# Backward keys by transposing DMA, state products and the second gating product moved late in the step

## The edit

For supertiles 3 to 14 the transposes and the copy out of PSUM are left out. The SyncE queue loads ktok from the stored qk with a transposing DMA, issued behind the transposing load of the next input. The first state product moves from the first third of the step to behind the q product; the second follows the V product of the second 128 tokens. The second gating product moves behind the k product. VectorE's additions to T, its scaling between them, and ScalarE's copy of the state and its store move late in the step with them.

```diff
--- before.py
+++ after.py
@@ -228,6 +228,17 @@
 
             return qx if q == 1 else qk[:]
 
+        KB0 = 3
+        NKB = NST - 1 - KB0
+
+        def kb_dma(q):
+
+            return KB0 <= q < NST - 1
+
+        def kt_no(q):
+
+            return min(q, KB0)
+
         XD = 4
         NXD = NST - XD
         GATE_S = 4
@@ -345,6 +356,11 @@
         def pr_store(e, j):
             e.wait_ge(d_sg, 2 * j + 2)
             e.dma_start(out=prs[st1(gate_of(j))[1]], in_=flat(prodT)).then_inc(st_pr, 16)
+
+        def load_kb(e, q):
+            e.wait_ge(st_qk, 16 * (q + 1))
+            e.wait_ge(p_kv, n_kv(q - 1))
+            e.dma_start_transpose(out=ktokT, in_=qks[st1(q)[1]][:, KB * D:(KB + 1) * D]).then_inc(ld_kt, 16)
 
         def sp_setup(e):
             e.dma_start(out=scT[:], in_=cT[:, :, :]).then_inc(ld_sc, 16)
@@ -463,9 +479,11 @@
                     sb_store(q, 0)
                 if s + 1 < NST:
                     h_load(s + 1)
+                if kb_dma(q):
+                    load_kb(e, q)
                 if s == NST - 1:
                     load_qk(e, 0)
-                if q < NST:
+                if q < NST and not kb_dma(q):
                     sb_store(q, 1)
                 if GATE_S - 1 <= s < GATE_S + 7:
                     gate_load(s - GATE_S + 1)
@@ -481,6 +499,8 @@
                     fold_store(s - FOLD_S)
                 if FOLD_S - 1 <= s < FOLD_S + 7:
                     fold_load(s - FOLD_S + 1)
+                if kb_dma(q):
+                    sb_store(q, 1)
                 if s == NST - 2:
                     e.wait_ge(st_w, 640)
                     e.wait_ge(st_gt, 16)
@@ -639,8 +659,11 @@
             ins.then_inc(p_kt, 1)
 
         def pe_kv(e, q, k):
+            if kb_dma(q):
+                e.wait_ge(ld_kt, 16 * (q - KB0 + 1))
             for h4 in range(4):
-                ins = e.matmul(P[c][:, h4 * 256:(h4 + 1) * 256], lhsT=ktok[:, k, h4 * 128:(h4 + 1) * 128],
+                m = 2 * h4 + k if kb_dma(q) else 4 * k + h4
+                ins = e.matmul(P[c][:, h4 * 256:(h4 + 1) * 256], lhsT=ktokT[:, m, :],
                                rhs=vbuf(q)[:, k, h4 * 256:(h4 + 1) * 256], start=True, stop=True)
             ins.then_inc(p_kv, 1)
 
@@ -854,8 +877,8 @@
                 else:
                     e.wait_ge(a_vs, 2 * j + 1)
                 tm(a if last else X, Wvs, hq, 1).then_inc(p_vs, 1)
-                if q < NST:
-                    e.wait_ge(a_kt, q + 1)
+                if q < NST and not kb_dma(q):
+                    e.wait_ge(a_kt, kt_no(q) + 1)
                     pe_kv(e, q, 1)
                 if s < NST:
                     e.wait_ge(a_ex, 2 * s + 1)
@@ -871,7 +894,7 @@
                     e.wait_ge(d_sp, 2 * j)
                 fm(c if last else a, Wu, hq, 512).then_inc(p_u, 1)
                 if 3 < s < NST:
-                    e.wait_ge(d_T, n_state(q, 0) + 1)
+                    e.wait_ge(d_sp, 2 * j)
                     tm(c, Wv, h, 0).then_inc(p_v, 1)
                 e.wait_ge(a_vs, 2 * j + (1 if last else 2))
                 fm(X, Wzm, hq, 0).then_inc(p_zm, 1)
@@ -890,7 +913,7 @@
                 fm(a, Wzm, hq, 512).then_inc(p_zm, 1)
                 if s == GATE_S + 8:
                     e.wait_ge(d_gt, 1)
-                if q < NST and has_kv(q, 1):
+                if q < NST and has_kv(q, 1) and not kb_dma(q):
                     if s == 3:
                         e.wait_ge(d_T, n_state(q, 0) + 1)
                     else:
@@ -899,9 +922,20 @@
                 if s < NST:
                     e.wait_ge(a_u, 2 * j + 1)
                     fm(Y, Wqk, h, 0).then_inc(p_q, 1)
+                if kb_dma(q):
+                    e.wait_ge(a_v, 2 * s + 1)
+                    pe_kv(e, q, 1)
                 e.wait_ge(d_vsn, 2 * j + 2)
                 e.wait_ge(a_zm, 2 * j + 1)
                 sg(X, 0)
+                if kb_dma(q):
+                    e.wait_ge(a_zm, 2 * j + 2)
+                    tm(a, Wv, h, 1).then_inc(p_v, 1)
+                    if has_kv(q, 1):
+                        e.wait_ge(d_T, n_state(q, 0) + 1)
+                        pe_kv(e, q, 0)
+                    e.wait_ge(d_sp, 2 * j + 1)
+                    fm(X, Wqk, h, 512).then_inc(p_k, 1)
                 if q < NST:
                     e.wait_ge(d_T, n_kv(q))
                     if s < NST:
@@ -909,7 +943,7 @@
                 else:
                     e.wait_ge(a_u, 2 * j + 2)
                 sg(c, 1)
-                if s < NST:
+                if s < NST and not kb_dma(q):
                     if s > 3:
                         e.wait_ge(a_zm, 2 * j + 2)
                         tm(a, Wv, h, 1).then_inc(p_v, 1)
@@ -1016,7 +1050,7 @@
                     e.wait_ge(v_bg, 2 * j + 1)
                     tm(b, Wst, h, 0).then_inc(r_zg, 1)
                     e.wait_ge(ld_v, 16 * (s + 1))
-                    e.wait_ge(ld_kt, 16 * s)
+                    e.wait_ge(ld_kt, 16 * (NKB + s))
                     e.wait_ge(v_bg, 2 * j + 2)
                     kv(s, 0)
                 if 1 <= s < NST:
@@ -1098,7 +1132,7 @@
             e.activation(out=scT[:], in_=scT[:], func=AF.Silu).then_inc(sc_rdy, 1)
 
         def act_kt(e, q):
-            e.wait_ge(p_kt, q + 1)
+            e.wait_ge(p_kt, kt_no(q) + 1)
             if q >= 1:
                 e.wait_ge(p_kv, n_kv(q - 1))
             e.activation(out=flat(ktok), in_=PB[b if q == 1 else c][:, 0:1024], func=AF.Copy).then_inc(a_kt, 1)
@@ -1245,7 +1279,7 @@
                     sumsq(s + 1)
                 e.activation(out=warm[0:1, j:j + 1], in_=zero[0:1, 0:1], func=AF.Gelu)
                 gelu_vs(j, 0)
-                if 0 < j and q < NST:
+                if 0 < j and q < NST and not kb_dma(q):
                     act_kt(e, q)
                 if s < NST:
                     e.wait_ge(d_q, q + 1)
@@ -1275,6 +1309,8 @@
                     exps(s)
                 for n in range(2):
                     silu_zm(j, n)
+                if kb_dma(q):
+                    act_state(e, q, 1)
                 if FOLD_S <= s < FOLD_S + 8:
                     kc = s - FOLD_S
                     e.wait_ge(ld_f, 16 * (kc + 1))
@@ -1398,7 +1434,7 @@
                             e.wait_ge(v_mrg, 2 * (s - 1) + n + 1)
                         else:
                             e.wait_ge(st_qk, 16 * NST)
-                            e.wait_ge(p_kt, NST)
+                            e.wait_ge(p_kt, KB0 + 1)
                         e.activation(out=tl[n][:], in_=P[(d, a)[n]][:, :], func=AF.Tanh, scale=0.5).then_inc(b_ml, 1)
                     for n in range(2):
                         e.wait_ge(r_mm, 2 * s + n + 1)
@@ -1594,7 +1630,7 @@
             def k_mults(q, pr):
                 e.wait_ge(p_k, q + 1)
                 if q >= 1:
-                    e.wait_ge(p_kt, q)
+                    e.wait_ge(p_kt, min(q, KB0))
                 mults(q, ((KB, 1, C[1][:, :, 0:64], d_kb),), pr)
                 mults(q, ((KF, 0, C[0][:, :, 1:65], d_kf),), pr)
 
@@ -1687,11 +1723,18 @@
                     e.wait_ge(ld_ga, 144)
                     e.wait_ge(p_gt, 1)
                     e.tensor_tensor(out=grow, in0=P[c][0:2, :], in1=grow, op=ALU.add).then_inc(d_gt, 1)
-                if q < NST and has_kv(q, 1):
+                if q < NST and has_kv(q, 1) and not kb_dma(q):
                     add_T(q, 1)
+                if kb_dma(q):
+                    add_T(q, 0)
                 gu_zm(j, 0)
                 gating(j, 0)
+                if kb_dma(q):
+                    e.wait_ge(d_T, n_state(q, 0) + 1)
+                    scale_T(q, 1)
                 gate_prod(j, 0)
+                if kb_dma(q) and has_kv(q, 1):
+                    add_T(q, 1)
                 gu_zm(j, 1)
                 if s < NST:
                     q_mults(s, Y)
```

## What the kernel has to compute

```python
def layer(x, c, ...):                       # x (16, 2048, 1024), float32
    shift, scale, gate = split(silu(c) @ w_ada + b_ada, 3)
    h = rmsnorm(x, norm_g) * (1 + scale) + shift
    (q, k, v, z_gla, ra_f, ra_b, u, vs, z_gmlp, m_gla, m_gmlp) = split(h @ w_in)
    # gated linear attention, 4 heads, chunks of 64, both directions
    log_a = max(log_sigmoid(ra @ alpha_w + alpha_b) / 16, -1.25)
    b = cumsum(log_a within the chunk)
    q_t = q * exp(b);  k_t = k * exp(-b);  k_end = k * exp(b_last - b)
    S_next = diag(exp(b_last)) * S + k_end.T @ v
    o = tril(q_t @ k_t.T) @ v + q_t @ S     # forward, and backward (strict)
    y_gla = (rmsnorm(o_fw + o_bw) * silu(z_gla)) @ w_br_gla
    # spatial gating, chunks of 128, 8 groups
    vs = layernorm(gelu(vs))
    sg = einsum('gts,bnsgc->bntgc', gmlp_ws, vs) + gmlp_bs
    y_gmlp = (gelu(u) * sg * silu(z_gmlp)) @ w_br_gmlp
    merged = sigmoid(m_gla) * y_gla + sigmoid(m_gmlp) * y_gmlp
    return rmsnorm(x + gate * (merged @ w_out), final_g)
```

## The kernel as it stood

| | |
|---|---|
| measured | 1489.62 us median of 3 runs (1482.95 to 1732.9) |
| profiled execution | 1487.91 us, span of its slowest core 1486.4 us |
| TensorE (PE) busy | 1404.0 us, 94% |
| VectorE (DVE) busy | 944.7 us, 64% |
| ScalarE (ACT) busy | 778.7 us, 52% |
| chain that ended last | PE 82%, DVE 6%, DMA 5%, ACT 3% |
| the 8 transposes of one supertile (L637) | 0.45 us |
| transposing load of the input (hT<-s_xn) | 7.1 us from issue to landing |

### One profiled run, no edit

One profiled execution on the slowest core, in us unless ns is written; L12 is line 12 of the kernel. 1 busy time (PEld: TensorE's weight loads), 2 busy tenths in 40 slices (PEclk: granted clock), 3 DMA queues, 4 the chain that ended last, 5 costly groups with the idle time before them and its releaser, 6 DMA issues.

```text
span 1486.4 us, 29224 instructions; the slowest of 8 cores (1473.8 to 1486.4 us)
## 1 busy us (share of the span) xinstructions
PE 1404.0 (94%) x10940; PEld 1034.8 (70%) x10940; DVE 944.7 (64%) x1404; ACT 778.7 (52%) x1182; POOL 38.9 (3%) x71
## 2 busy tenths in 40 slices
PE   3766999999999999999999999999999999999998
PEld 0343767777777767777687777777778777777776
DVE  1546699999889988886634565445544456544554
ACT  1434767777777776765434443354433544335442
POOL 1200000000000000000000000000000000000000
PEclk9896999999999999999999999999999999999999
DMA  9998467777877654356483543535535354354512
GB/s 279 188 188 196 116 179 180 197 198 185 206 189 188 183 164 136 114 184 227 180 267 93 177 157 111 165 102 171 157 113 181 98 177 157 110 165 103 170 65 79
DMA packets 143603, 241.40 MB, mean 162 GB/s; under 512 B 83360, under 2 KB 83616, under 8 KB 137576
## 3 DMA queue, kind: packets, MB, share of 16 engines
q1 hardware_dynamic: 132056, 218.27, 46.3%
q0 software_dynamic: 11264, 21.01, 10.7%
q10 hardware_dynamic: 144, 0.26, 0.0%
HBM read 158.52 MB, written 93.86 MB: 170 GB/s over the span
## 4 chain that ended last, share of the span: by engine, by line
PE 82%; DVE 6%; DMA 5%; ACT 3%; issue 2%; SPq 1%; another core or an unknown queue 1%; POOL 0%; DVEq 0%; ACTq 0%; POOLq 0%
PE ps L930 30%; PE ps L658 18%; PE ps L923 14%; PE ps L651 13%; DMA W<-w_in 2%; DMA W<-w_ada 1%; DVE T L1728 1%; PE ps L954 1%; DVE Cf L1489 1%; PE ps L947 1%; PE ps L687 1%; PE ps L680 1%; ACT L1160 1%; PE ps L643 1%; DVE xn L1530 1%
## 5 line engine op out<-in xcount | busy, mean ns | idle before, releaser
L930 PE MATMUL ps<-hT,W 128*128 128x256 bf16 x2048 | 226.1, 273 | 0.8 <-DVE T L1728 0.6
L658 PE MATMUL ps<-hT,W 128*128 128x256 bf16 x1920 | 218.8, 275 | 3.9 <-DVE G L1566 2.2
L930 PEld LDWEIGHTS ps<-hT,W 128*128 128x128 bf16 x2048 | 199.2, 98 | 29.2 <-issue 6.3
L658 PEld LDWEIGHTS ps<-hT,W 128*128 128x128 bf16 x1920 | 189.0, 99 | 31.1 <-issue 4.3
L1839 DVE SCALAR_TENSOR_TENSOR tmm<-tmm,ps 128x1024 f32<-128x1024 f32 x32 | 39.1, 1221 | 232.2 <-PE ps L930 232.2
L651 PE MATMUL ps<-W,hT 128*128 128x512 bf16 x608 | 141.5, 388 | 14.3 <-DMA W<-w_in 8.5
L651 PEld LDWEIGHTS ps<-W,hT 128*128 128x128 bf16 x608 | 59.1, 99 | 85.1 <-issue 24.2
L923 PE MATMUL ps<-W,hT 128*128 128x512 bf16 x512 | 116.6, 381 | 0.0
L923 PE MATMUL ps<-W,vb 128*128 128x512 bf16 x480 | 108.5, 379 | 0.0
L930 PE MATMUL ps<-Cf,W 128*128 128x256 bf16 x960 | 107.3, 273 | 0.0
L1294 ACT ACTIVATE al4f<-ps 128x512 bf16<-128x512 f32 x16 | 9.6, 597 | 175.6 <-PE ps L947 175.6
(11 more groups left out here) (221 smaller groups left out, 2395.4 us busy)
## 6 DMA issues: line engine op xcount, KB each, us to landing
xt<-x SPq DMA_DIRECT2D x32, 512.0 KB, 5.7
xt<-s_qk SPq DMA_DIRECT2D x16, 1024.0 KB, 5.6
s_qk<-qk SPq DMA_DIRECT2D x15, 1024.0 KB, 4.8
W<-s_wst SPq DMA_DIRECT2D x6, 2048.0 KB, 9.0
W<-w_ada SPq DMA_DIRECT2D x8, 1024.0 KB, 13.8
s_pr<-prodT SPq DMA_DIRECT2D x16, 512.0 KB, 6.3
hT<-s_hts SPq DMA_DIRECT2D x16, 512.0 KB, 4.8
vb<-s_v SPq DMA_DIRECT2D x16, 512.0 KB, 6.6
```

The lines of the kernel that those rows point to most:

```text
L658: ins = e.matmul(P[pr][:, m * ST:(m + 1) * ST], lhsT=W[:, kc, c0 + m * 128:c0 + (m + 1) * 128], rhs=h[:, kc, :], start=(kc == 0), stop=(kc ...
L930: ins = e.matmul(P[pr][:, m * ST:(m + 1) * ST], lhsT=W[:, kc, c0 + m * 128:c0 + (m + 1) * 128], rhs=h[:, kc, :], start=(kc == 0), stop=(kc ...
```

## Timing with the edit

Change in run time: +2.7%.

The changed kernel takes 1527.66 us (median of 6 runs), the kernel before 1484.98 us (median of 6 runs, the three of above among them). The ratio is 1.0272, with a 95% interval of 1.0258 to 1.0287: slower by about 40 us. The medians are 42.7 us apart. One execution of the kernel before, at 1732.9 us, fell in a slower state that shows now and then whatever the kernel, and the ratio leaves it out.

The account below looks back on a forecast made before the run. TensorE was taken to bound the step (39.05 of 39.69 us), VectorE close behind; 3.7 us idle less 0.45 and about 0.4 gives 2.85 us, times 12 is 34 us on 1486: forecast 1520 us, between 1502 and 1535.

Parts of the forecast that it names:

- about a microsecond of slack: Steady-state step: VectorE takes 11.14 us from first gating block to small product's split, TensorE 12.16 us over its corresponding stretch.
- The length of the tail: VectorE from the first state product's end to the z products: about 16.3 us, against 12.6 us of TensorE work.
- TensorE's idle time: TensorE idle some 3.7 us in each step, part before the vs product, which needs q's result, part before z.
- The net cost: Per changed step: 3.7 us idle less 0.45 for transposes and about 0.4 for old wait and overlaps, 2.85 us.
- the sum: Over twelve steps of the kernel: 2.85 us each, 34 us, added to 1486 us.
- no wait for the transposing load: Keys' transposing load: some 20 us lie between the keys' store and its use, so no wait was expected.

## Afterwards

### Why the prediction was right, and where it missed

**The direction and the mechanism were right.** The forecast was 1520 us, slower by some 34 us; measured were 1527.66 us, slower by about 40. It was given with little confidence: 0.54 for slower by over 2%, 0.42 for a change within 2%. The main cause is the one that was named: the two additions to the backward state T and the scaling between them were moved to the end of the step, ahead of the multiplications of q and k that TensorE needs for its next products. VectorE had about a microsecond of slack there and got about four of work. With the width of just these three operations cut from 1024 columns to 8 (these states are then not computed), and everything else of the change kept, the kernel took 1492.84 us, at 1.0045 of the time before where the whole change is at 1.0272. With three of the four scaling instructions left out, 0.99 us in a step, it took 1514.23 us, at a ratio of 1.0188, and an ordinary step fell from 42.29 to 41.32 us. The time follows the length of VectorE's tail (its work from the first state product's end to the split of the small product) one for one, as long as TensorE waits for it.

**The length of the tail was right.** It was put at 16.3 us by adding up the spacing of VectorE's starts; VectorE ran from 452.77 to 469.14, 16.4 us. TensorE's idle time was put at 3.7 us in a step; the trace shows 3.44 us in that step and 2.97 us in an ordinary one. The waits lie where they were expected: before the vs product (1.52 us, for q's multiplications) and before z (1.18 us, for the split of the small product), with smaller ones before the gating product. The net cost was put at 2.85 us for each of twelve steps. With TensorE's transposes put back, and so without the new DMA, the ten steps that hold a whole tail (from small product to small product, means over the cores) grew by 2.3 to 3.4 us, 2.87 on the mean. That this comes out so near is in part luck: an ordinary step, of which the sum was made, grew by 2.6 us, and the last three of the ten by 3.1 to 3.4.

**Taking out the transposes bought nothing.** The sum took off 0.45 us in each step for them. With the transposes and their copy put back, and the late order kept, the step was 42.29 us, as without them: they fall into the time in which TensorE waits for VectorE. The sum is none the worse for it, since it had put the idle time against TensorE's work without them; but it left the reader with a gain from the DMA that there isn't. The Trainium skill, page "DMA: Bandwidth & Descriptors", section "DMA Transpose (X-bar)", calls TensorE's transpose useful when the data is already on the chip; here it is, and the trace agrees: on TensorE the transposes cost 0.45 us at most and in this order nothing, by DMA they brought waits.

**The step that failed was: no wait for the transposing load.** It was taken to have 20 us between the store of the keys and their use. But it stands in the queue behind the next input's own round trip, and that begins only when VectorE has normalized the input. In one step of the changed kernel the input's store took 4.18 us, the issue of its two transposing loads held the queue for 2.85 and 3.63 us, and the keys took 7.01 us more: they landed 0.14 us before the product that uses them started, which had waited 0.35 us for them. In the first steps, with weights and gate columns also on the way, the product waited up to 4.69 us. With the transposes back on TensorE and no such load, the whole kernel took 1523.32 us instead of 1527.66: the load costs 4.3 us by the medians, more than half of the 7.7 us by which the forecast fell short. The slowest core of the profiled execution was one of the three on which the waits for the keys were longest, 6.3 to 7.0 us in sum on each.

**The end of the phase was taken for a step like the others.** From the small product of step 15 to the first product of phase 2 the kernel before takes 84.95 us and the changed one 92.72 us (means over the cores), 7.8 us more. The last two of the twelve tails lie there, for which the sum had 5.7 us. On one core TensorE waits 1.80 and 1.18 us for the first of them, 0.28 and 2.68 us for the second, and behind the last wait its clock has fallen: the 16 matmuls of the vs product take 5.20 us where they take 3.62 us elsewhere. The first line is the timeline's, the second that of the windows view, with granted clock, DMA share and GB/s at its end:

```profile
710.05 5.20 PE L674 MATMUL ps<-W,hT 128*128 128x512 bf16 x16 [2.68 <-DVE qk L1515]
704.00:714.00 10.00, 7.04 (x42) 3.93 (x41) 9.83 (x13) 3.45 (x4) 0.00 (x0) 0.83 0.79 282
```

The mean granted clock was 0.83 over these 10 us, and 1.00 in the 10 us on either side. Waits and slow matmuls make 7.5 us. They are there with the transposes put back too (92.79 us; 2.68 us, then 5.24 us). With T's operations cut to 8 columns all but 1.0 us of the loss is gone (85.94 us, the last wait 0.38 us, the 16 matmuls 3.61 us). So it belongs to the T work and not to the DMA. Without the DMA the twelve tails cost 0.7 us ahead of the ten steps, 28.7 us in them and 7.8 us here, 37 us together where the sum had 34.

### What to carry to other kernels

Work that is taken off the busiest engine is worth something only while that engine is the one that is waited for. Before moving work of a second engine, add up that engine's starts from the last product it reads to the result that the first engine needs next, and compare it with the first engine's work over the same stretch: here 11.1 against 12.2 us, and of the 3.8 us of T work that was added 2.6 us came back in an ordinary step. A load that was moved behind others in one queue is to be costed from the moment at which the others can be issued, and not from the moment at which its own data is ready.

### What was not expected of the hardware

The issue of a transposing load is no small thing for the queue that makes it. The two for the input held the SyncE queue for 6.6 us together in one step of the changed kernel and for 5.7 us in one of the kernel before. Over the loads into hT the median was 2.20 us each before and 3.16 us in the changed kernel (each on its slowest core), while that of the keys' load was 1.22 us. The rest of that queue waits for it.

A wait can cost more than its length. After a wait of 4.69 us for the keys, the state product, the gating products and the next 16 matmuls ran at a granted clock of 0.64 on the mean, so for the most part at 1.2 and not at 2.4 GHz, and the 16 matmuls took 4.95 us instead of 3.62. A wait of 2.68 us at the end of the phase was followed by 16 matmuls in 5.20 us. The waits of 1.5 and 1.2 us in the ordinary steps left the clock at 1.00. The Trainium skill, page "TensorE: Matmul & The Clock Gate", section "Part 1: The HAM clock gate (the "warmup" mystery)", has TensorE fall to 1.2 GHz when it has been idle; this trace agrees, with the 0.64 behind the wait of 4.69 us.
